# RWKV delta rule in chunks: compact recurrent state, updated inside a PSUM bank, with the state parts of w and y issued ahead of the value parts

## The edit

The four chunks are computed as before; storage, order and place of the matmuls differ.

- The state is compact: 128 partitions x 8 pairs x 64, without the zero blocks. The DVE memset of it (L1734) goes.
- State parts have K = 64: each head's matmul sits on one 64 x 64 quarter of the array, and the two heads of a pair use two different quarters (`scan_state_to_w`, `scan_state_to_y`).
- w of a pair's two heads goes to two halves of the partitions; `sides(c)` says which. w, y, u, ds and vt have fixed banks.
- u is solved from both halves of the rows: even heads with the inverse in `sc_`, odd heads with a copy in `inv_odd` on the other half. The last inverse level on DVE is four instructions per group with 2 heads each, where it was two with 4 heads.
- The state increment is 16 matmuls with 64 columns of `kbrow`; they accumulate in `ds_bank` on top of the old state, which an identity matmul of 128 x 512 has put there. DVE then makes the new state in one multiplication by `pc`.
- Per chunk PE issues: state to w, identity matmul, state to y, solve, transpose of v, values to w of the next chunk, increment, values to y. The transposes and bonus products of v come inside the loop.

```diff
-            dve.memset(state, 0.0).then_inc(*W.mark("placed"))
-            dve.wait_ge(*W.at("placed"))
+            dve.nop().then_inc(*W.mark("placed"))
...
-                        for rows, c in ((LOW, 2 * q + 1), (HIGH, 2 * q)):
-                            ins = dve.tensor_tensor(sc_[rows, h0:h0 + 4, c, 0:64], inv[rows], both[rows, :, 64:128], ALU.add)
+                        for rows, other, c in ((LOW, HIGH, 2 * q + 1), (HIGH, LOW, 2 * q)):
+                            dve.tensor_tensor(sc_[rows, h0:h0 + 4:2, c, 0:64], inv[rows, 0:4:2], both[rows, 0:4:2, 64:128], ALU.add)
+                            ins = dve.tensor_tensor(inv_odd[other, q, h0 // 2:h0 // 2 + 2, :], inv[rows, 1:4:2], both[rows, 1:4:2, 64:128], ALU.add)
...
+            def scan_state_to_w(c):
+
+                for hp in range(HP):
+                    for hd, r in enumerate((LOW, HIGH)):
+                        last = pe.matmul(w_bank[hp // 4][sides(c)[hd], (hp % 4) * 64:(hp % 4 + 1) * 64], kr[r, hp, c, 0, :], state[r, hp, :],
+                                         start=False, stop=(hp % 4 == 3), skip_group_check=True)
+                return last
...
+            def scan_solve(c):
+
+                mine, other = sides(c)
+                for hp in range(HP):
+                    pe.matmul(u_bank[0][mine, hp * 64:(hp + 1) * 64], sc_[mine, 2 * hp, c, 0:64], wsb[mine, hp * 64:(hp + 1) * 64],
+                              start=True, stop=True)
+                    last = pe.matmul(u_bank[1][mine, hp * 64:(hp + 1) * 64], inv_odd[other, c // 2, hp, :], wsb[other, hp * 64:(hp + 1) * 64],
+                                     start=True, stop=True)
+                return last
...
+            scan_values_to_w(0).then_inc(w_done, 1)
             for c in range(NC):
...
+                if c:
+                    pe.wait_ge(*W.at(f"st{c - 1}"))
+                    scan_state_to_w(c).then_inc(w_done, 1)
+                    if c < NC - 1:
+                        pe.matmul(ds_bank[:, :], ident, w_["hid"][:, 0:512], start=True, stop=False, skip_group_check=True)
+                    if c >= 2:
+                        pe.wait_ge(yr_copied, c - 1)
+                    scan_state_to_y(c)
+                pe.wait_ge(w_copied, 2 * c + 2)
+                scan_solve(c).then_inc(u_done, 1)
+                if c:
+                    pe.wait_ge(vt_copied, c)
+                scan_turn_values(c).then_inc(vt_done, 1)
+                if c < NC - 1:
+                    scan_values_to_w(c + 1)
+                pe.wait_ge(u_copied, 2 * c + 2)
+                if c < NC - 1:
+                    scan_update(c).then_inc(ds_done, 1)
+                scan_values_to_y(c).then_inc(yr_done, 1)
```

More of the change, by code:

```diff
@@ L794, in _, with scan_values_to_w @@
                     last.then_inc(*banks.filled())
+            for b in range(7):
+                pe.wait_ge(bank_free[b], banks.count[b])
             pe.wait_ge(*W.at("placed"))
[L797 to L828, removed]
+            def scan_values_to_w(c):
                 for hp in range(HP):
@@ L831, in _ @@
                         hh = 2 * hp + hd
[L832 to L836, removed]
-            for c in range(NC):
[L839 to L843, removed]
@@ L845, in _ @@
-            for c in range(NC):
-                pe.wait_ge(*banks.emptied(f"yr{c}"))
+                        last = pe.matmul(w_bank[hp // 4][sides(c)[hd], (hp % 4) * 64:(hp % 4 + 1) * 64], sc_[:, hh, c, 0:64], vu[:, c, hh * 64:hh * 64 + 64],
+                                         start=(hp % 4 == 0), stop=(c == 0 and hp % 4 == 3), skip_group_check=True)
+                return last
[5 more added lines that the diff above has]
+                return last
@@ new lines, in scan_update, with scan_turn_values @@
+            def scan_update(c):
+                for hp in range(HP):
+                    for hd, r in enumerate((LOW, HIGH)):
+                        hh = 2 * hp + hd
+                        last = pe.matmul(ds_bank[r, hp * 64:(hp + 1) * 64], kbrow[:, hp, c, r], vu[:, c, hh * 64:(hh + 1) * 64],
+                                         start=(c == 0 and hp == 0), stop=(hp == HP - 1), skip_group_check=True)
+                return last
+            def scan_turn_values(c):
+                other = sides(c)[1]
+                for hp in range(HP):
+                    last = pe.transpose(vt_bank[:, hp * 64:(hp + 1) * 64], vu[other, c, hp * P:(hp + 1) * P], ident[other, other])
+                return last
@@ L1733, in _ @@
                 dve.wait_ge(*banks.emptied(f"t6_{g}"))
-            dve.memset(state, 0.0).then_inc(*W.mark("placed"))
-            dve.wait_ge(*W.at("placed"))
+            dve.nop().then_inc(*W.mark("placed"))
             pcv = pc[:].rearrange("p (h c) -> p h c", h=HP)
[L1737 to L1759, removed]
-                    ins.then_inc(*W.mark(f"st{c}"))
-                    dve.wait_ge(*W.at(f"st{c}"))
-            dve.nop().then_inc(*W.mark(f"st{NC - 1}"))
             bonus = w_["k"]
```

57 lines of the change are left out of this document (44 added, 13 removed).

## What the kernel has to compute

```python
def step(state, inp):
    r_t, w_t, k_t, v_t, kk_t, a_t = inp
    s_kk = jnp.einsum('bhij,bhj->bhi', state, kk_t)
    state = (state * w_t[:, :, None, :]
             - s_kk[..., None] * (kk_t * a_t)[:, :, None, :]
             + v_t[..., None] * k_t[:, :, None, :])
    return state, jnp.einsum('bhij,bhj->bhi', state, r_t)
...
y = ((y - mean) * lax.rsqrt(var + GN_EPS) * lnx_g + lnx_b)
y = y + jnp.sum(r * k * r_k, axis=-1, keepdims=True) * v
y = y.reshape(B, S, D) * jax.nn.silu(g)
return y @ w_out
```

## The kernel as it stood

| | us |
|---|---|
| median of 3 runs | 1479.67 |
| lowest, highest | 1472.07, 1480.68 |
| the profiled execution | 1474.09 |
| its span | 1472.0 |
| PE, DVE, ACT busy in the span | 1191.1, 433.2, 231.8 |
| PE from the first L810 to the first L851 (1034.46 to 1087.48) | 53.02 |

### Profiler output for the unedited kernel

The page is one execution under the profiler, slowest core; times in us unless marked ns, Lnnn a source line. Parts: engine busy times, 40 slices in busy tenths (PEclk is TensorE's granted clock), DMA queues, the critical chain, the costliest instruction groups (busy, mean ns, idle before and its releaser), DMA issues. The chain is left out here.

```text
span 1472.0 us, 17104 instructions
## 1 busy us (share of the span) xinstructions
PE 1191.1 (81%) x7146; PEld 772.4 (52%) x7146; DVE 433.2 (29%) x917; ACT 231.8 (16%) x421; POOL 41.8 (3%) x45
## 2 busy tenths in 40 slices
PE   6899675688778878778773699999779949998895
PEld 3786564222222222222223586799677837576774
DVE  1347424210101100110113704775351240137112
ACT  2041212000000000000001201332110210026121
POOL 0000000100000000000002000000000000000000
PEclk8999786799999999999995899999889979999897
DMA  9845814499999999999966134300011413332110
GB/s 368 308 161 213 307 57 182 193 424 426 426 426 429 427 426 428 427 427 426 428 283 200 58 116 170 114 3 4 2 44 58 171 57 111 118 115 86 42 74 28
DMA packets 75705, 322.43 MB, mean 219 GB/s; under 512 B 9216, under 2 KB 10240, under 8 KB 63104
## 3 DMA queue, kind: packets, MB, share of 16 engines
q1 hardware_dynamic: 72512, 311.10, 53.4%
q0 software_dynamic: 3136, 10.49, 1.9%
HBM read 309.25 MB, written 12.32 MB: 218 GB/s over the span
## 5 line engine op out<-in xcount | busy, mean ns | idle before, releaser
L445 PE MATMUL bank<-work,ring 128*128 128x256 f32 x1536 | 347.1, 388 | 21.6 <-DVE work L1840 5.8
L445 PEld LDWEIGHTS bank<-work,ring 128*128 128x128 f32 x1536 | 296.7, 194 | 71.2 <-issue 12.7
L634 PE MATMUL bank<-ring,work 128*64 128x512 f32 x1024 | 251.6, 644 | 38.4 <-DMA ring<-in_w_up 24.9
L634 PEld LDWEIGHTS bank<-ring,work 128*64 128x64 f32 x1024 | 78.0, 141 | 190.3 <-issue 168.5
L648 PE MATMUL bank<-ring,work 128*64 128x512 f32 x512 | 116.9, 599 | 16.5 <-DVE work L1569 16.5
L1566 DVE TENSOR_TENSOR work<-bank,work 128x256 f32<-128x256 f32 x32 | 13.6, 424 | 316.1 <-ACT work L1073 316.1
L648 PEld LDWEIGHTS bank<-ring,work 128*64 128x64 f32 x512 | 33.9, 136 | 78.9 <-issue 54.8
L273 DVE RECIPROCAL rst<-root 128x256 f32<-128x256 f32 (+1 forms) x12 | 22.6, 1886 | 131.2 <-ACTq L284 131.2
L445 PE MATMUL bank<-xt,ring 128*128 128x256 f32 x256 | 56.3, 381 | 2.7 <-DVE xt L1805 2.2
L1573 DVE COPY work<-bank 128x512 f32<-128x512 f32 x32 | 22.1, 692 | 121.6 <-PE bank L648 121.6
L720 PE MATMUL bank<-ring,work 128*128 128x512 f32 x128 | 55.8, 594 | 0.8 <-issue 0.8
(11 more groups left out here) (389 smaller groups left out, 1223.5 us busy)
## 6 DMA issues: line engine op xcount, KB each, us to landing
ring<-in_w_gate SPq DMA_DIRECT2D x32, 2048.0 KB, 17.7
ring<-in_w_up SPq DMA_DIRECT2D x32, 2048.0 KB, 22.1
ring<-in_w_down SPq DMA_DIRECT2D x32, 2048.0 KB, 22.6
ring<-in_ada_w SPq DMA_DIRECT2D x12, 2048.0 KB, 12.0
ring<-in_a_w_in SPq DMA_DIRECT2D x8, 2048.0 KB, 7.7
ring<-in_w_in SPq DMA_DIRECT2D x5, 2048.0 KB, 17.1
yrow_scratch<-work SPq DMA_DIRECT2D x64, 128.0 KB, 21.7
ring<-in_ple_gate SPq DMA_DIRECT2D x4, 2048.0 KB, 8.3
```

Of the source, the lines that this page charges most:

```text
L445: last = pe.matmul(bank[:, j * T:(j + 1) * T], w[:, c, fs[i + j] * P:(fs[i + j] + 1) * P], rhs[:, c, :], start=(c == 0), stop=(c == nc_ - 1))
L634: last = pe.matmul(psum[2 + p_][64 * half:64 * half + 64, :], x_c, gate_up[:, c, half], start=(c == 0), stop=(c == DC - 1))
```

## Measured

Run time went down by 1.5%.

| us | before | after |
|---|---|---|
| median | 1477.66 (4 runs, 1472.07 to 1480.68) | 1454.18 (4 runs, 1450.96 to 1456.43) |
| profiled execution, its span | 1474.09, 1472.0 | 1450.96, 1448.8 |
| first DVE instruction of the last inverse level to the first group mean | 61.38 | 41.08 |
| first value matmul of w to the first group mean | 53.02 | 31.07 |
| first group mean to the end of the span | 384.5 | 384.3 |

The changed kernel takes 0.985 of the time before (95% interval 0.982 to 0.9879). Of the 23.1 us between the two profiled executions, 20.3 lie in the stretch of the change (61.38 - 41.08) and 0.2 behind it. The other 2.6 lie in front of it.

The account below looks back on a forecast made before the run. The prediction saw a serial ring of PE, DVE and ACT, not loads, as the bound. Terms 2.0 + 8.2 + 15.2 + 5.0 + 0.9 gave 31.3 us against 53.0, 21.7 less: 1455 us, range 1447 to 1466.

Parts of the forecast that it names:

- Last inverse level: DVE ahead of the loop: 32 small instructions take 9.9 us instead of 7.02; with the memset gone, +2.0 together.
- Chunk 0: First chunk of the loop: 6.3 us of groups and waits plus 1.9 for the lower clock, 8.2 together.
- the term for the clock: Chunk 0: lower clock over 4 to 5 us, the first two groups, +1.9; at the most 1.7 more.
- Chunks 1 and 2: Middle chunks of the loop: 7.6 us each, 15.2 together, at full clock, PE pauses below 1 us.
- Chunk 3 and the copy of y: End of the loop: chunk 3 takes 5.0 us, including 0.6 waiting for u, then the last copy of y 0.93.
- The identity matmul: Chunks 1 and 2: 0.97 us on PE replaces 1.77 of DVE additions and one of two multiplications.
- The median: Whole kernel: saving 21.7 us gives 1452.4 from the profiled execution, 1458.0 from the earlier median; the middle, 1455, was forecast.
- The solve does not pair: Solve in every chunk: each takes 1.94 us, crossed quarters may fail too; saving 16 to 17, about 1460; chance 0.13.
- Value groups do not pair: Value groups sharing rows: 11 groups cost 0.96 us more each, +10.6; saving 11, time 1466; chance 0.04.
- The lower clock stays: Loop and what follows: in all 17 us slower, 1494; chance 0.07 for part or all of the loop, 0.03 slower by over 1%.
- The gain is larger: Loop: clock rises in the first group and shape changes are free; saving 25, time 1451; included in the forecast's 0.68.
- The change doesn't do what it says: Loop: hiding fails, a copy or two a chunk stands free (0.8 to 1.1 us), about 1461; chance 0.05.

Follow-up runs that it names:

- e1: Changed kernel plus seven unread 128 x 512 matmuls in PE's pause before chunk 0; chunk 0 6.33 us instead of 9.92, w to first group mean 27.49.
- e3: Changed kernel with value groups and increment issuing one column half's heads first, then the other's; w to first group mean 6.0 us longer than 31.07.
- e4: Changed kernel without the identity matmul, DVE adding the old state before multiplying; w to first group mean 1.1 us shorter.
- e2: Changed kernel with each solve issuing all even heads, then all odd heads; w to first group mean 34.19 us against 31.07.
- e11: Kernel before the change plus six unread 128 x 512 matmuls in PE's pause ahead of the loop; w to first group mean 53.06 us against 53.02.
- e7: Changed kernel starting chunk 0 after inverse groups 0 to 3, placing 4 to 7 during chunks 0 and 1; 1444.62 us, ratio 0.9789.
- e8: e7 without the identity matmul, DVE adding the old state, transposes and bonus products of chunks 1 and 2 one step later; 1448.12 us.
- e9: e8 plus two unread 128 x 512 matmuls in PE's pause; 1439.33 us, ratio 0.9767.
- e10: e7 plus two unread 128 x 512 matmuls in PE's pause; 1445.88 us, ratio 0.9796.

## Review

### Why the prediction came out as it did

The forecast was 1455 and 21.7 us of saving from the last inverse level to the group means; the runs gave 1454.18, and the traces 20.3 us there.

- *Last inverse level.* 32 instructions took 1023.50 to 1033.17, 9.67 us, forecast 9.9. The small instruction lasts 0.28 to 0.29 us, and writing to the other half of the partitions costs nothing more. To PE's start it is 10.01 us against 8.36 before: +1.65, forecast +2.0.
- *Chunk 0: the step that missed.* Forecast 8.2, measured 9.92. The chain of groups and waits was right, as e1 shows (6.33 against 6.3); the term for the clock was mis-sized, +1.9 forecast and +3.6 measured, which is its stated upper bound. I had let the lower clock end after the first two groups, by its 3.61 us behind a pause of 5.28. It lasted until about 1042.4, nearly the whole chunk. The pause that is 1.5 us longer does not explain this by itself: behind the same 6.79 us the lower level lasted 8.9 us of chunk 0 here and 5.7 in e3, and behind 3.3 us of idle the kernel before had a clock of 0.56 over the 6.44 us of w in chunk 2 and of 1.00 in chunk 1. What sets the length stays open.
- *Chunks 1 and 2.* Forecast 7.6, measured 7.72 and 7.74, without idle time and at a clock of 1.00. Changes of shape cost about 0.1 us; the transposes took 0.63 with theirs instead of 0.47, mostly because the eight themselves took 0.55 and not 0.37. A change at the price of a whole matmul, 0.27 us, did not happen.
- *Chunk 3 and the copy of y.* Forecast 5.9, measured 5.69. The wait for u was 0.15 and not 0.6 us.
- *The identity matmul.* It was forecast at 0.97 us and took 1.06, so its price was about right. But I weighed it against the old additions of 1.77 us and not against the single one of 0.7 us that the compact state allows. e4 shows that this one would have been the shorter way.
- *The median.* The sum from the profiled execution gave 1452.4, and it took 1450.96: the level and the loop saved 1.4 us less than forecast, while the program in front of the change gave 2.6 that no step foresaw, 2.2 of it in the first 40 us, and 0.2 came behind. That 1455 stood so near to the median is in part luck: it owes something to this, and to the middle that I took between two starting points.

The rivals. *The solve does not pair* falls: about 1.0 us in every chunk at the full clock, the crossed quarters of chunk 2 too, and e2 is the price of the opposite, though 0.75 and not 1.0. *Value groups do not pair* falls; its price of 10.6 was not reached in e3 (6.0, or 7.6 at the full clock), where the halves still overlap at the borders. *The lower clock stays* happened for one chunk alone. Of *The gain is larger* neither condition held. *The change doesn't do what it says* falls: both copies are hidden, and no wait stands where I had none.

Where the gain lies is read best from chunk 1, whose matmuls all ran at the full clock in both kernels (the earlier trace rows and the timeline above), in us from start to start:

| chunk 1 | before | after |
|---|---|---|
| w | 3.88 | 1.07 + 0.98 (state, values) |
| y and solve | 2.13 + 2.00 | 2.01 (state to y, solve) + 1.03 (values to y) |
| increment, with the identity matmul | 1.98 | 0.94 + 1.06 |
| transposes (before: behind the loop) | 0 | 0.63 |
| PE idle, waiting for the state | 3.29 | 0 |
| sum | 13.28 | 7.72 |

So of 5.56 us a chunk 3.3 are the wait that is hidden, 1.8 the pairing of w and 1.1 the pairing of the solve; the increment gains nothing, since the identity matmul takes what its pairs save. The experiments price single parts: issuing in turn 6.0 us (values) and 3.1 (solve), state to y early 4.3, values to w early 0.6, and the update in the bank costs 1.1. These do not add up to the 21.95 us, and e3 also undoes the pairs of values to y, which the kernel before had already. The pairing of the state groups and the compact state were not undone.

### What to carry to other kernels

Where engines hand small work round in a ring, first look for work that needs none of what the ring waits for and issue it there; then count the matmuls by the quarter of the array that they hold, since two quarters fed in turn cost half. Moving an addition onto PE did not pay here, since PE was by then the bound and each identity matmul is on the path. And a long pause ahead of a dense stretch can cost twice, by itself and by the clock behind it (3.6 us in e1). Filling the pause does not always help: in the kernel before it gave nothing, since later waits brought the lower clock back (e11). Here starting on half of the inverses was worth more (8.4 us, of which 3.6 by the clock of that execution) than any edit of the loop that was tried.

### What the runs showed of the hardware

- A later-issued matmul starts ahead of an earlier one where its part of the array is free (in e2 L849 at 1052.40, L846 at 1052.45), so two blocks on different parts overlap at their border: 0.75 and 0.69 us lost instead of 0.96.
- Quarters one above the other, and crossed quarters, pair like diagonal ones: 16 matmuls of 64 x 64 in about 1.0 us (32 of them in 2.01 us in chunk 1, 2.02 in chunk 2).
- At a granted clock of 0.50 the starts of 16 paired value matmuls take 1.75 us (1038.95 to 1040.70) and at 1.00 0.98 us (1048.20 to 1049.18), 1.8 and not 2 times as long.
- How long the lower clock lasts does not follow from the pause ahead of it. In the kernel before it lasted 3.61 us behind a pause of 5.28; behind pauses of 3.3 us w ran at 1.00 in chunk 1 and at 0.56 in chunk 2. Behind a pause of 6.79 us it lasted 8.9 us in the changed kernel and 5.7 in e3. Behind a pause of 1.93 us the clock was 1.00 in e7 and 0.55 over the first 3.8 us in e8.
- Code that no edit touched took 380.0 to 385.9 us from the first group mean to the end. PE was busy in 317.2 us of the shortest (e9, mean clock 0.92) and in 323.5 of the longest (e10, 0.90), so the difference lies in PE's own work and its clock. This is more than most single edits here are worth, so they can be told apart only in the trace of their own stretch.
